# Up-projection weights of a hybrid encoder block loaded as eleven double blocks in place of 22 single ones

### What is the reference?

```python
def encoder_layer(x, c, ...):
    mod = silu(c) @ w_ada + b_ada                       # shift, scale, gate for both sub-layers
    h = rmsnorm(x, norm1_g) * (1 + sc1) + sh1
    q, k, v, u = split(h @ w_in)                        # 1024 -> 4 x 512
    a = neighborhood_attention(rmsnorm(q), rmsnorm(k), v, rpb)   # 8 rows x 16 columns of a 64-wide grid
    p = multiscale_pool(u, w_pool, pool_scale)
    x = x + g1 * (concat(a, p) @ w_out)                 # output projection
    h = rmsnorm(x, norm2_g) * (1 + sc2) + sh2
    up = dwconv3(h @ w_up, conv_w, conv_b)              # w_up is 1024 x 5632, float32
    gate, val = split(up)                               # 2 x 2816 channels
    return x + g2 * ((silu(gate) * val) @ w_down)       # w_down is 2816 x 1024
```

### What does the change do?

The 22 blocks become 11, each with 256 gate and 256 value channels; a block still comes by two transfers, so there are 22 for each part in place of 44. One piece of a transfer, the part that lies side by side in SBUF, has 256 elements in place of 128. The places of the weights in SBUF, and the points in GpSimd's program at which they are loaded, are as before. TensorE takes its 128 columns out of the wider block and waits on the double block's semaphore.

```diff
-        wup_u = [abf(32 + 4 * j if j < 8 else (4 * (j - 8) if j < 16 else 4 * j), [8, 256]) for j in range(NJ)]
+        wup2 = [abf(32 + 8 * m if m < 4 else (8 * (m - 4) if m < 8 else 8 * m), [8, 512]) for m in range(11)]
...
-        l_wup = [sem("l_wup%d" % j) for j in range(NJ)]
+        l_wup = [sem("l_wup%d" % m) for m in range(11)]
...
-                            pe.wait_ge(l_wup[j], 32 * (part + 1))
+                            pe.wait_ge(l_wup[j // 2], 32 * (part + 1))
...
-                                                lhsT=wup_u[j][:, kc, which * 128:(which + 1) * 128],
+                                                lhsT=wup2[j // 2][:, kc, which * 256 + j % 2 * 128:
+                                                                  which * 256 + j % 2 * 128 + 128],
...
-            def load_up(j):
-                pool.dma_start(out=wup_u[j][:, :, 0:128],
-                               in_=wup_v[:, :, j * 128:(j + 1) * 128]).then_inc(l_wup[j], 16)
-                pool.dma_start(out=wup_u[j][:, :, 128:256],
-                               in_=wup_v[:, :, FF + j * 128:FF + (j + 1) * 128]).then_inc(l_wup[j], 16)
+            def load_up(m):
+                pool.dma_start(out=wup2[m][:, :, 0:256],
+                               in_=wup_v[:, :, m * 256:(m + 1) * 256]).then_inc(l_wup[m], 16)
+                pool.dma_start(out=wup2[m][:, :, 256:512],
+                               in_=wup_v[:, :, FF + m * 256:FF + (m + 1) * 256]).then_inc(l_wup[m], 16)
...
-                        load_up(2 * h - 4)
-                        load_up(2 * h - 3)
+                        load_up(h - 2)
...
-                for j in range(8, 18):
-                    load_up(j)
+                for m in range(4, 9):
+                    load_up(m)
...
-                for j in range(18, NJ):
-                    load_up(j)
+                for m in range(9, 11):
+                    load_up(m)
```

### What did one profiled run look like?

One profiled execution on the slowest core, in us unless ns is written; L12 is line 12 of the kernel. 1 busy time (PEld: TensorE's weight loads), 2 busy tenths in 40 slices (PEclk: granted clock), 3 DMA queues, 4 the chain that ended last, 5 costly groups with the idle time before them and its releaser, 6 DMA issues.

```text
span 2008.0 us, 36636 instructions; the slowest of 8 cores (1985.6 to 2008.0 us)
## 1 busy us (share of the span) xinstructions
PE 1706.8 (85%) x11084; PEld 1026.0 (51%) x11084; DVE 1115.8 (56%) x2508; ACT 995.7 (50%) x2098; POOL 735.2 (37%) x722
## 2 busy tenths in 40 slices
PE   2419998876789999999947998888687999999998
PEld 1204542223467777777724554222245777777774
DVE  0003436653567777777723444666255777777774
ACT  0026656754555445444425664666364544554452
POOL 3233305315543333333453331520655333333333
PEclk9658995558899999999978999555798999999999
DMA  9972109529891101101462100950999310011011
GB/s 129 150 174 98 35 1 138 97 72 192 225 152 43 34 32 43 43 22 44 86 178 99 67 31 25 139 107 32 133 276 148 74 43 33 33 44 43 22 43 43
DMA packets 139320, 171.90 MB, mean 86 GB/s; under 512 B 98918, under 2 KB 99046, under 8 KB 137848
## 3 DMA queue, kind: packets, MB, share of 16 engines
q0 software_dynamic: 110432, 60.04, 24.8%
q1 hardware_dynamic: 28696, 109.52, 15.8%
HBM read 195.99 MB, written 33.57 MB: 114 GB/s over the span
## 4 chain that ended last, share of the span: by engine, by line
PE 64%; ACT 7%; POOL 7%; DVE 6%; issue 6%; DMA 6%; POOLq 3%; DVEq 1%; ACTq 0%; SPq 0%
PE ps L830 28%; PE ps L845 14%; PE ps L708 6%; PE ps L695 6%; POOLq L605 3%; PE ps L779 3%; PE ps L762 3%; DMA s_arena<-w_ada 3%; DMA x<-s_arena 3%; DVE s_arena L1229 2%; DVE ps L1146 2%; ACT s_arena L957 1%; PE ps L659 1%; POOL s_arena L1252 1%; ACT s_arena L971 1%
## 5 line engine op out<-in xcount | busy, mean ns | idle before, releaser
L830 PE MATMUL ps<-s_arena 128*128 128x258 bf16 x5632 | 682.9, 275 | 22.6 <-DVE s_arena L1212 16.2
L830 PEld LDWEIGHTS ps<-s_arena 128*128 128x128 bf16 x5632 | 550.6, 98 | 170.5 <-issue 25.8
L1326 POOL TENSOR_TENSOR s_arena<-s_arena 128x256 bf16<-128x256 f32 x352 | 256.8, 732 | 583.0 <-ACT s_arena L1015 550.8
L1209 DVE SCALAR_TENSOR_TENSOR s_arena<-ps,s_convw,s_arena 128x256 f32<-128x256 f32 x704 | 336.7, 478 | 195.4 <-ACT s_arena L1003 167.5
L1003 ACT ACTIVATE s_arena<-ps,s_convb,s_convw 128x256 f32<-128x256 f32 x352 | 198.7, 564 | 466.9 <-PE ps L830 466.8
L1212 DVE SCALAR_TENSOR_TENSOR s_arena<-ps,s_convw,s_arena 128x256 f32<-128x256 f32 x704 | 340.2, 483 | 75.2 <-DVE s_arena L1209 2.3
L845 PE MATMUL ps<-s_arena 128*128 128x512 bf16 x1408 | 366.8, 382 | 12.6 <-DVE s_arena L1229 7.6
L1007 ACT ACTIVATE s_arena<-ps,s_convb,s_convw 128x256 f32<-128x256 f32 x352 | 195.9, 557 | 16.9 <-POOL s_arena L1326 16.9
L845 PEld LDWEIGHTS ps<-s_arena 128*128 128x128 bf16 x1408 | 135.1, 98 | 126.9 <-issue 35.5
L779 PE MATMUL ps<-s_arena 128*128 128x192 bf16 (+5 forms) x576 | 137.7, 336 | 51.8 <-ACT s_arena L957 39.9
L957 ACT ACTIVATE s_arena<-ps 128x360 bf16<-128x360 f32 (+7 forms) x288 | 129.0, 466 | 90.0 <-DVE ps L1146 84.7
(11 more groups left out here) (81 smaller groups left out, 1451.0 us busy)
## 6 DMA issues: line engine op xcount, KB each, us to landing
s_arena<-w_up POOLq DMA_DIRECT2D x88, 256.0 KB, 15.6
s_arena<-xs SPq DMA_DIRECT2D x37, 512.0 KB, 5.2
s_arena<-xp SPq DMA_DIRECT2D x32, 512.0 KB, 5.9
x<-s_arena SPq DMA_DIRECT2D x32, 512.0 KB, 7.9
s_arena<-x SPq DMA_DIRECT2D x32, 512.0 KB, 3.3
s_arena<-w_ada POOLq DMA_DIRECT2D x48, 256.0 KB, 12.6
s_arena<-w_down POOLq DMA_DIRECT2D x44, 256.0 KB, 32.5
s_arena<-rpbT SPq DMA_DIRECT2D x8, 1160.0 KB, 6.8
```

The costliest lines, as they stand in the source:

```text
L830: ins = pe.matmul(bank(2 * st_ + which)[:, 0:258], lhsT=wup_u[j][:, kc, which * 128:(which + 1) * 128], rhs=h2T[:, kc, grp * 256:grp * 256 ...
L1209: dve.scalar_tensor_tensor(out=buf, in0=bank(2 * st_ + w)[:, 0:256], scalar=cw[:, ch, 0:1], in1=buf, op0=ALU.mult, op1=ALU.add).then_inc(d ...
L1326: pool.tensor_tensor(out=G[:, k % GSLOTS, :], in0=cv[st_], in1=sg[st_], op=ALU.mult).then_inc(g_G, 1)
```

### What were the times without the change?

| | |
|---|---|
| time, median of 3 runs | 2004.43 us (2001.93 to 2004.65) |
| the profiled execution: its own time, its span | 2009.61 us, 2008.0 us |
| cores, shortest and longest span | 1985.6 and 2008.0 us |
| TensorE, VectorE, ScalarE, GpSimd busy | 85%, 56%, 50%, 37% |
| mean use of the 16 DMA engines by GpSimd's queue and by SyncE's | 24.8%, 15.8% |
| up-weight transfers | 88 of 256 KB, median 15.6 us from issue to landing |

### What was predicted before the run?

GpSimd's issuing of up-weight transfers was taken as what everything else waits for, twice. Gains of 2 x (12 + 3.5) = 31 us, less 2 us for paired loads, gave 29 us: 1975 us, range 1962 to 1990 us.

### Did it help?

The kernel now needs 1.2% less time.

| | before | after |
|---|---|---|
| median time of all 19 runs | 2006.69 us | 1980.41 us |
| median as compared further down | 2004.4 us | 1980.0 us |
| ratio, 95% interval | | 0.9878 (0.9860 to 0.9897), some 24.5 us |
| slowest core of the profiled execution, mean of the 8 | 2008.0, 1995.8 us | 1977.3, 1968.6 us |
| packets of GpSimd's queue | 110432 | 64672 |

1975 us was forecast, with 1962 to 1990 us around it. In some executions, of any of these kernels, the cores of a die show a lower granted clock and the time is longer; the ratios, the second row and all times further down leave those slow runs out.

What follows compares the result with a forecast made beforehand.

Steps and rivals of the forecast that it cites:

- A transfer of as many pieces, each twice the size, costs GpSimd the same: Output-projection head: issuing one up-weight transfer stays about 0.9 us, with half as many, so about 9 us against 22.1 us.
- The first gate product of the feed-forward stage comes 3.5 us sooner, twice: Opening the feed-forward stage, 8 issues become 4 ahead of w_down's: 3.5 us sooner, once per half of the kernel.
- Something else takes the place of the first wait in the output-projection stage: Output-projection stage: the x1 ring may become the next wait, each tile stored and its buffer reloaded; a store took 9.49 us.
- The stage's floor is 79 us: Output-projection stage: 64 us for 16 tiles plus some 15 us start and tail, against 97 us; at most 18 us gain.
- 12 us for a stage: Output-projection stage: the gain counted for each half of the kernel, 12 us.
- 13 us less ahead of the first add: Output-projection head: fewer GpSimd issues before the first residual add take off 13 us, unless another wait takes its place.
- a packet costs nearer the same, so that stores get faster too: Output-projection stage's weight packets: doubled size at nearly the same cost, 46 us per engine if the same, against up to 92.
- The 72 ns: GpSimd's weight queue: time per packet, from 24.8% of 2008 us over 110432 packets on 16 engines.
- 2 us for loads that come in pairs: Up-weight loads of the whole kernel: 2 us taken off the summed gain because loads now come in pairs.

### Why was the prediction right, and a little too large?

The forecast was 1975 us, 29 us below before; the measured gain is 24.5 us. The main cause of that gain is GpSimd's time for issuing transfers, ahead of its first add in the output-projection stage and of its first gate product in the feed-forward stage: about 16.5 us of it by the traces. The other 8 us come from the DMA engines, which carry the same bytes in half as many packets. (Putting GpSimd's time back by memsets, in the output-projection stages alone, cost 9.5 us in the traces and 6.7 us between the times; the difference is within the intervals.)

Right:

- *A transfer of as many pieces, each twice the size, costs GpSimd the same.* It costs 0.87 us either way. The first residual add came 8.7 us after the stage's first issue; the forecast was 9 us.
- *The first gate product of the feed-forward stage comes 3.5 us sooner, twice.* 18.5 us became 15.0 us on every core, and nothing behind it took it back: from the first gate product of part 1 to the end it is 475.8 us before and 476.0 us after. That is 7.0 us. Longer memsets of GpSimd, in both stages, made these heads 5.7 and 5.9 us longer than short ones in the output-projection stage alone, and that stage 2.0 and 2.8 us: 16.4 us in the traces, 14.9 us between the times (2001.6 and 1986.7 us).
- *Something else takes the place of the first wait in the output-projection stage.* It does: the x1 stores. With GpSimd's lost time put back by memsets in this stage alone, and the large packets kept, the kernel took 1986.7 us against 1980.0 us, and the stages 91.3 and 93.5 us against 86.8 and 88.5 us. So 10.3 us less ahead of the first add are worth 4.5 to 5 us of the stage.
- *The stage's floor is 79 us.* Without 8 of its 10 up-weight transfers the stage of part 1 took 79.5 us: 64.2 us of adds, one every 3.9 us, and 15.3 us for start and tail, where the forecast had 64 and 15 us. The kernel took 1968.1 us.

Too large:

- *12 us for a stage* was the mis-sized term; it measured 9.4 us in part 0 and 8.1 us in part 1. It was formed as 13 us less ahead of the first add, of which 1 us is lost again. The 13 us came from the slowest core, where the first add had come after 22.1 us; four cores had 17.4 us, the mean was 19.2 and 19.5 us, and the head lost 10.5 and 10.8 us. Of these 1.0 and 2.7 us were lost again.
- The step that failed is *a packet costs nearer the same, so that stores get faster too*. The 72 ns from which it went was an average over a queue that also carries packets of 2 and 4 KB. The packet records of the traces, mean of the eight cores, give 43.7 ns for 256 bytes and 66.6 ns for 512 bytes, 1.52 times as much. The 20480 packets of the stage took 20480 x 43.7 / 16 = 56 us of each engine, the 10240 new ones 43 us: 13 us less, not up to 46 us. In the changed kernel the stores did not get faster: their median from issue to landing in the stage, mean of the eight cores, went from 8.0 and 7.8 us to 9.1 and 8.7 us, since the first of them now start 10 us earlier and meet the weights. Larger packets with the head as long as before did speed them up, but only to 7.2 and 7.1 us. The adds took 70.3 and 72.1 us after, and 69.3 and 69.4 us before.
- *2 us for loads that come in pairs* was a term for nothing: in both traces every up block had landed at least 26 us before TensorE's first matmul with it. Its 2 us brought the forecast nearer to the measured time by luck: without them it would have been 1973 us.

Of fixed cost per packet the Trainium skill says, on its page "DMA: Bandwidth & Descriptors" in the section on why small descriptors are slow, that each carries about 3 cycles beside one for every 32 bytes. By that a 512-byte packet would take 19 cycles for 11, 1.73 times as long, an estimate from the page. The 1.52 measured here agree that part of the cost is fixed, make that part larger, and decide. The same page, under its specifications, says of transfers below 512 bytes that the DMA engines do a read-modify-write; no run here can tell that cost from the fixed one.

How the two causes act together: the output-projection stage has a chain through its head, the time that GpSimd issues ahead of its first add, and a load on the DMA engines. In the stage's window on the slowest core their busy share was 1.07 before and 1.01 after (the time of all packets, some of which overlap), so shortening the head alone pushes stores into the same weights. The rows are those of the windows view, before and then after (start:end, us, busy of PE, PEld, DVE, ACT and POOL, PEclk, DMA share, GB/s):

```profile
441.86:539.09 97.23, 70.89 (x386) 34.34 (x385) 40.11 (x80) 44.51 (x80) 55.09 (x37) 0.83 1.07 211
```

```profile
438.81:525.89 87.08, 68.97 (x386) 33.37 (x385) 40.10 (x80) 44.50 (x80) 46.42 (x27) 0.91 1.01 236
```

With small packets and the loads spread between the adds the head was 7 us and the kernel still took 2003.2 us: the adds took 2.4 and 8.6 us longer, and the stage's end waited for the last weights, 0.6 us after whose landing GpSimd's drain ended. With large ones in the same arrangement it took 1987.7 us; of those 15.5 us, 7.0 are the feed-forward heads and 7.0 the two stages. The division into 16.5 and 8 us holds for this order (packets first, then the head); a kernel with small packets, all of them at the start, and only the issue time shortened was not run.

### What carries over to other kernels?

Where an engine that issues transfers also computes, count its issues ahead of its first piece of work: fewer and larger ones pay at once, if nothing stands right behind. Then look at what runs beside them, for half of what a shorter head gave went to stores that met the same weights sooner. Before moving transfers out of the way, look at the next barrier: here it ended only when the last of them had landed. A cost per packet has to be read for the size in question, never from a queue's average. And when an experiment puts a cost back, read in its trace how much it really put back before its total is believed.

### What did the runs show of the hardware?

- GpSimd takes 0.87 us to issue a transfer of 1024 pieces, of 256 or of 512 bytes, 0.74 us for 512 pieces of 512 bytes, and 0.53 us for 128 pieces of 2 KB (w_down, 22 in 11.7 us): mostly a fixed cost, little for a piece.
- With 20 small transfers in a row GpSimd stood for up to 4.7 us on the last ones (in part 0 the first add came after 17.4 us on four cores, after 20.6 to 22.1 us on the other four); with 10 large ones, or with 20 of 512 pieces, on no core. No run tested why.
- A packet of GpSimd's queue took 21 ns with 4 bytes, 44 ns with 256, 67 ns with 512, 215 ns with 2048 and 386 ns with 4096 (means of the eight cores; the first two and the last two from the kernel before, the middle one from the kernel after): a fixed 21 ns and about 9 ns for 100 bytes, an estimate from these five.
- GpSimd's drain at a barrier ended 0.4 to 0.7 us after its last transfer had landed, in both kernels with the loads between the adds, on all eight cores and in both parts.
- A GpSimd memset with a wait for its own end costs 0.54 us beyond the memset.
- A 512 KB store lands in 3.8 us with few weights beside it and in 9.2 us with all of them.
- On the slowest core before, TensorE stood from 455.0 to 469.7 us, and the granted clock was at its lower level, 1.2 GHz, from 457.7 to 474.8 us; the next tile's matmuls took 5.75 us in place of 3.62 us. After, it stood there for 1.4 us, and the clock stayed at 2.4 GHz from 444.4 to 505.8 us. Over the stage the granted clock was 0.83 and then 0.91 of full speed, and the busy time fell from 70.9 to 69.0 us. This is no third part of the gain: the chain of waits runs there through the stores, not through these matmuls.
